# One queue for the prologue's loads, and an output projection by whole units, in a hybrid decoder step on eight cores

**Profile.** One profiled execution on the slowest core, in us unless ns is written; L12 is line 12 of the kernel. 1 busy time (PEld: TensorE's weight loads), 2 busy tenths in 40 slices (PEclk: granted clock), 3 DMA queues, 4 the chain that ended last, 5 costly groups with the idle time before them and its releaser, 6 DMA issues.

```text
span 946.5 us, 14439 instructions; the slowest of 8 cores (934.7 to 946.5 us)
## 1 busy us (share of the span) xinstructions
PE 897.1 (95%) x4864; PEld 457.2 (48%) x4864; DVE 442.9 (47%) x725; ACT 258.2 (27%) x504; POOL 103.8 (11%) x201
## 2 busy tenths in 40 slices
PE   1599989999999999999999999999989999999996
PEld 1253556665456456545654444444434444444442
DVE  4455746665562532343236765556563241242236
ACT  2435243422142212202224452332132101101122
POOL 1210011200120000100012100121020000000002
PEclk9998999999999999999999999999999999999998
DMA  6881663263870962373566797225484471372403
GB/s 139 210 174 19 132 111 57 34 134 70 173 124 23 179 155 55 72 164 80 106 99 163 185 247 125 47 47 100 84 145 78 83 128 27 64 134 45 89 23 156
DMA packets 57991, 101.29 MB, mean 107 GB/s; under 512 B 42079, under 2 KB 42736, under 8 KB 50608
## 3 DMA queue, kind: packets, MB, share of 16 engines
q0 software_dynamic: 8784, 60.99, 36.1%
q1 hardware_dynamic: 48542, 38.72, 16.0%
q10 hardware_dynamic: 594, 0.68, 0.4%
HBM read 140.57 MB, written 11.40 MB: 161 GB/s over the span
## 4 chain that ended last, share of the span: by engine, by line
PE 89%; DMA 5%; DVE 2%; issue 2%; ACT 2%; POOL 1%; SPq 0%; DVEq 0%; ACTq 0%; POOLq 0%
PE ps L447 85%; DMA ring<-w_a 2%; PE ps L544 1%; DMA xres<-xp 1%; DVE R L344 1%; DMA xres<-xs 1%; ACT R L340 1%; DMA hT<-R 1%; PE ps L748 1%; ACT R L338 0%; PE ps L729 0%; DVE xres L348 0%; PE ps L749 0%; PE ps L712 0%; POOL stat L344 0%
## 5 line engine op out<-in xcount | busy, mean ns | idle before, releaser
L447 PE MATMUL ps<-hT,ring 128*128 128x512 bf16 (+3 forms) x2728 | 515.0, 346 | 12.9 <-DMA ring<-w_a 8.2
L447 PEld LDWEIGHTS ps<-hT,ring 128*128 128x128 bf16 x2728 | 263.6, 98 | 245.6 <-issue 19.8
L338 ACT ACTIVATE sgt<-ps 128x512 f32<-128x512 f32 (+3 forms) x217 | 115.2, 533 | 441.1 <-PE ps L447 381.1
L447 PE MATMUL ps<-ring,R 128*128 128x512 bf16 (+1 forms) x1020 | 222.5, 379 | 1.6 <-DVE R L344 1.6
L344 DVE TENSOR_TENSOR R<-ps,sgt 128x384 bf16<-128x384 f32 (+2 forms) x110 | 66.4, 604 | 235.6 <-PE ps L447 227.9
L447 PEld LDWEIGHTS ps<-ring,R 128*128 128x128 bf16 (+1 forms) x1020 | 100.7, 99 | 120.4 <-issue 3.1
L344 DVE TENSOR_TENSOR xres<-xres,ps 128x512 f32<-128x512 f32 (+1 forms) x102 | 69.7, 686 | 66.2 <-PE ps L447 66.0
L340 ACT ACTIVATE R<-xres 128x1024 bf16<-128x1024 f32 (+2 forms) x44 | 45.6, 1037 | 110.7 <-DVE xres L348 51.2
L447 PE MATMUL ps<-ring,hT 128*128 128x512 bf16 (+1 forms) x280 | 69.0, 403 | 5.4 <-DMA ring<-w_a 3.0
L447 PE MATMUL ps<-R,ring 128*128 128x384 bf16 (+2 forms) x320 | 71.0, 345 | 0.0
L205 POOL DMA_DIRECT2D ring<-w_f x34 | 18.6, 549 | 320.9 <-PE ps L447 319.4
(11 more groups left out here) (94 smaller groups left out, 434.8 us busy)
## 6 DMA issues: line engine op xcount, KB each, us to landing
ring<-w_f POOLq DMA_DIRECT2D x30, 1024.0 KB, 10.1
ring<-w_a POOLq DMA_DIRECT2D x24, 1024.0 KB, 10.1
xres<-xp SPq DMA_DIRECT2D x16, 512.0 KB, 14.1
y_p<-xres SPq DMA_DIRECT2D x15, 512.0 KB, 2.9
R<-xp SPq DMA_DIRECT2D x8, 512.0 KB, 5.5
ring<-w_f POOLq DMA_DIRECT2D x4, 768.0 KB, 8.7
R<-sgla SPq DMA_DIRECT2D x2, 1024.0 KB, 12.3
gss<-R SPq DMA_DIRECT2D x8, 256.0 KB, 5.1
```

Source lines behind the costliest of these rows:

```text
L338: T.op('act', lambda e: e.activation(out=out, in_=in_, func=func, scale=scale, bias=bias), reads=rd, writes=wr)
L447: return [(lambda e, k=k: e.matmul(out, lhsT=lw(k), rhs=rx(k), start=(k == 0), stop=(k == K - 1))) for k in range(K)]
```

**Starting point.**

| what | value |
|---|---|
| median of 3 runs | 945.72 us (945.27 to 947.89) |
| the profiled execution's own time | 947.75 us |
| span of its slowest core (core 7) | 946.5 us; the other cores 934.7 to 944.4 us |
| TensorE (PE) busy | 897.1 us, 95% |
| VectorE, ScalarE, Pool busy | 442.9, 258.2, 103.8 us |
| PE by fortieths of the span (tenths) | 1599989999999999999999999999989999999996 |
| granted PE clock in the same slices | 9998999999999999999999999999999999999998 |
| a 1 MB slab from issue to landing, median | 10.1 us |

**Reference program.**

```python
h = _rmsnorm(x, g_mix)
u, q, k, v, og, zr, ga, gb = jnp.split(h @ w_in, IN_SPLIT_IDX, axis=-1)
pool_out, new_buf = _pool_mix(u, pool_buf, start_pos, w_pool_group, pool_scale)   # trailing windows 2/4/8/16
y_a = pool_out @ w_pool_proj
loga = jax.nn.log_sigmoid((zr @ w_gk_up + b_gk).astype(f32)) / GLA_TAU
o, new_S = _gla(qh, kh, vh, loga, gla_S.astype(f32), seg_lens)                     # gated linear attention
o = o * lax.rsqrt(jnp.mean(o * o, axis=-1, keepdims=True) + EPS) * g_gla_norm.astype(f32)
o = o * jax.nn.silu(og.reshape(B, T, GLA_HEADS, GLA_DV).astype(f32))
y_b = o.reshape(B, T, GLA_WIDTH).astype(x.dtype) @ w_gla_proj
merged = jax.nn.sigmoid(ga) * y_a + jax.nn.sigmoid(gb) * y_b
x = x + merged @ w_out
h2 = _rmsnorm(x, g_ffn)
gate, up = jnp.split(h2 @ w_ffn_in, 2, axis=-1)
x = x + (jax.nn.silu(gate) * up) @ w_ffn_out
```

**Patch.** The loads of the prologue that stood on SP's queue, and the broadcast of `g_mix` on ScalarE's, all go to Pool's queue, in a fixed order, with the four slabs between them and without the waits on other loads; the export copy `pbh` moves behind the loop. Six smaller things change with it: the zeroing covers rows 0 to 31 of unit S alone; the pooling windows stand later in the order behind the first loop; the transposes at the end of the sample's recurrence step move from step `sB1` to step `sR`; the output projection does both halves of a unit before the next unit, S last, and releases both slabs at the end; the first FFN group of the first pass takes its third slab after two blocks of the first two; the group's order in the second pass stays.

```diff
--- before.py
+++ after.py
@@ -368,7 +368,7 @@
         slabs += [('f', 0), ('f', 1), ('f', 2), ('g', 0), ('g', 1)] + [('f', j) for j in range(3, 15)]
     sl = {'issued': 0, 'done': [False] * len(slabs), 'next': 0, 'limit': 1}
 
-    def slab_topup(after=()):
+    def slab_topup():
         while sl['issued'] < min(len(slabs), sl['limit']):
             j = sl['issued']
             if j - NRING >= 0 and not sl['done'][j - NRING]:
@@ -383,7 +383,7 @@
                 dst, src = ring[i][:, 0:3072], w_f2[x]
             else:
                 dst, src = ring[i][:, :], sgla.rearrange("p s c v -> p (s c v)")
-            T.dma('pool', f'd_ring{i}', [(dst, src)], reads=after, writes=[dst])
+            T.dma('pool', f'd_ring{i}', [(dst, src)], writes=[dst])
             sl['issued'] += 1
 
     def next_slab(kind, x):
@@ -406,12 +406,12 @@
     def ucol(u):
         return (SC, SR, 8) if u == 'S' else (u * 128, 128, u)
 
-    def load_x(p, u, after=()):
+    def load_x(p, u, q='sp'):
         if u == 'S':
-            T.dma('sp', 'd_x8', [(xres[0:16, 8, :], meta[:, :]), (xres[32:96, 8, :], xs[:, :])], writes=[xres[0:96, 8, :]])
+            T.dma(q, 'd_x8', [(xres[0:16, 8, :], meta[:, :]), (xres[32:96, 8, :], xs[:, :])], writes=[xres[0:96, 8, :]])
         else:
             t0 = p * PT + u * 128
-            T.dma('sp', f'd_x{u}', [(xres[:, u, :], xp[t0:t0 + 128, :])], reads=after, writes=[xres[:, u, :]])
+            T.dma(q, f'd_{q}{u}', [(xres[:, u, :], xp[t0:t0 + 128, :])], writes=[xres[:, u, :]])
 
     def nstat(xt, jk, r, us):
         col = stat[:, us * 8:us * 8 + 8]
@@ -460,27 +460,34 @@
         pe(mmK(b, r, n, lambda k: src[:, k, c0:c0 + r], rk, K), [rg, src[:, 0:K, c0:c0 + r]], [banks[b][:, :]])
         return banks[b][0:r, 0:n]
 
-    T.dma('pool', 'd_wz', [(wz[:, :], w_z[:, :])], writes=[wz[:, :]])
+    def more_slab():
+        sl['limit'] += 1
+        slab_topup()
+
+    mset(xres[0:32, 8, :], 0.0)
     mset(negh[:, :], -0.5)
     act(stat[0:1, 7:8], negh[0:1, 0:1], AF.Square)
-    mset(xres[0:SR, 8, :], 0.0)
-    load_x(0, 'S')
     T.dma('act', 'd_id', [(cs[:, 0:128], cst[:, 0:128])], writes=[cs[:, 0:128]])
-    T.dma('act', 'd_gm', [(gmix_bc[:, :], g_mix.partition_broadcast(128))], writes=[gmix_bc[:, :]])
-    load_x(0, 0)
-    load_x(0, 1)
-    slab_topup(after=[xres[0:SR, 8, :]])
-    for u in range(2, 8):
-        load_x(0, u, after=[ring[0][:, :]])
+    load_x(0, 'S', 'pool')
+    T.dma('pool', 'd_gm', [(gmix_bc[:, :], g_mix.partition_broadcast(128))], writes=[gmix_bc[:, :]])
+    load_x(0, 0, 'pool')
+    slab_topup()
+    for u in range(1, 6):
+        load_x(0, u, 'pool')
+    more_slab()
+    for u in range(6, 8):
+        load_x(0, u, 'pool')
+    T.dma('pool', 'd_cs', [(cs[:, 128:NCS], cst[:, 128:NCS])], writes=[cs[:, 128:NCS]])
     T.dma('act', 'd_wgk', [(wgk_s[:, :], w_gk[:, :])], writes=[wgk_s[:, :]])
     T.dma('act', 'd_ps', [(pscale_c[:, :], pscale[:, :])], writes=[pscale_c[:, :]])
     T.dma('act', 'd_gn', [(gn_bc[:, :], g_gn.partition_broadcast(128))], writes=[gn_bc[:, :]])
-    T.dma('sp', 'd_cs', [(cs[:, 128:NCS], cst[:, 128:NCS])], reads=[xres[:, 7, :]], writes=[cs[:, 128:NCS]])
-    T.dma('sp', 'd_hi', [(hist[0:120, 0, :], spool[0:120, :]), (hist[0:120, 1, :], spool[120:240, :])],
-          writes=[hist])
-    T.dma('sp', 'd_ws', [(gffn_bc[:, 0:864], wsd[:, 0:864]), (ws3[:, :], wsd[:, 864:1152])],
+    T.dma('pool', 'd_wz', [(wz[:, :], w_z[:, :])], writes=[wz[:, :]])
+    more_slab()
+    T.dma('pool', 'd_hi', [(hist[0:120, 0, :], spool[0:120, :]), (hist[0:120, 1, :], spool[120:240, :])], writes=[hist])
+    T.dma('pool', 'd_ws', [(gffn_bc[:, 0:864], wsd[:, 0:864]), (ws3[:, :], wsd[:, 864:1152])],
           writes=[gffn_bc[:, 0:864], ws3[:, :]])
-    T.dma('sp', 'd_pbh', [(pbh[:, :, :], spool.rearrange("(s r) c -> s r c", r=15)[:, 4:15, :])])
+    T.dma('pool', 'd_wpg', [(wpg_b[:, :], w_pg[:, :])], writes=[wpg_b[:, :]])
+    more_slab()
     cpy(ident_b[:, :], cs[:, C_ID:C_ID + 128])
     mset(Sf[:, :, :], 0.0)
     mset(zrT[:, :], 1.0)
@@ -767,11 +774,13 @@
                     slab_release(ssb['j'])
                     oTs = uTM[:, 0:384]
                     act(oTs, p1[:, 0:384], AF.Copy)
+
+            def sR():
+                if isS:
+                    oTs = uTM[:, 0:384]
                     pe([(lambda e, h=h: e.matmul(bo[0:96, h * 128:(h + 1) * 128], lhsT=oTs[:, h * 96:(h + 1) * 96],
                                                  rhs=cs[:, C_ID:C_ID + 128], start=True, stop=True)) for h in range(4)],
                        [oTs, cs[:, C_ID:C_ID + 128]], [bo[:, :]])
-
-            def sR():
                 sq = sqb[0:r, :]
                 act(sq, bo[0:r, :], AF.Square, scale=DV ** -0.5)
                 T.op('dve', lambda e: e.tensor_reduce(out=gcol[0:r, 0:4], in_=sq.rearrange("p (h v) -> p h v", h=4), op=ALU.add, axis=AX.X),
@@ -804,9 +813,6 @@
             for i in range(nu + 3):
                 if i < nu:
                     n1s(i)
-                if i in (5, 7, 8):
-                    sl['limit'] += 1
-                    slab_topup()
                 if 1 <= i <= nu:
                     n1a(i - 1)
                 if 2 <= i <= nu + 1:
@@ -823,28 +829,28 @@
             uproj(ru, 'A', 3)
             sl['limit'] = len(slabs)
             slab_release(j_v)
-            T.dma('pool', 'd_wpg', [(wpg_b[:, :], w_pg[:, :])], writes=[wpg_b[:, :]])
+            T.dma('sp', 'd_pbh', [(pbh[:, :, :], spool.rearrange("(s r) c -> s r c", r=15)[:, 4:15, :])])
             pS, pA, pB = prep('S'), prep('A'), prep('B')
             pS[0]()
-            windows('A', 3)
             uproj(ru, 'B', 0)
             pS[1]()
             pA[0]()
+            windows('A', 3)
             uproj(ru, 'B', 1)
             pS[2]()
             pA[1]()
+            pB[0]()
+            windows('B', 0)
+            uproj(ru, 'B', 2)
             pS[3]()
+            pA[2]()
+            pB[1]()
+            windows('B', 1)
+            uproj(ru, 'B', 3)
+            pA[3]()
+            pB[2]()
             upool_s1(ru)
-            windows('B', 0)
-            pA[2]()
-            pB[0]()
-            uproj(ru, 'B', 2)
-            windows('B', 1)
-            pA[3]()
-            pB[1]()
-            uproj(ru, 'B', 3)
             slab_release(j_u)
-            pB[2]()
             pB[3]()
             j_og, rog = next_slab('a', 2)
             og_all(rog, [lambda: upool_s2(0), lambda: (upool_s2(1), windows('B', 2)), lambda: upool_s2(2),
@@ -960,11 +966,9 @@
             ps = tm(rg[:, :], lambda k: w[:, k, :], u, src=merged)
             xh = xres[0:r, us, half * 512:(half + 1) * 512]
             stt(xh, ps, 0.5, xh, ALU.mult, ALU.add)
-        for u in units:
+        for u in list(range(8)) + (['S'] if has_s else []):
+            c0, r, us = ucol(u)
             oproj(u, 0, r0)
-        slab_release(j0)
-        for u in units:
-            c0, r, us = ucol(u)
             oproj(u, 1, r1)
             nstat(xres[0:r, us, :], hb_of(u), r, us)
             prev.append(u)
@@ -972,6 +976,7 @@
                 v = prev.pop(0)
                 n2a(v)
                 norm_t(hb_of(v), v)
+        slab_release(j0)
         slab_release(j1)
         n2a(prev[0])
         norm_t(hb_of(prev[0]), prev[0])
@@ -1074,13 +1079,14 @@
                     for j in subs[-1][5]:
                         slab_release(j)
             if nf < 8:
-                for blk in cols:
-                    for (sub, ns, wgt, wup, rr, js) in subs:
-                        for _ in ffn_blk(blk, wgt, wup, rr, sub, ns):
-                            tick()
-                        if blk == cols[-1]:
-                            for j in js:
-                                slab_release(j)
+                seq = [(0, 0), (1, 0), (0, 1), (1, 1), (2, 0), (2, 1)] if has_s else [(0, 0), (0, 1), (1, 0), (1, 1)]
+                for bi, k in seq:
+                    (sub, ns, wgt, wup, rr, js) = subs[k]
+                    for _ in ffn_blk(cols[bi], wgt, wup, rr, sub, ns):
+                        tick()
+                    if bi == len(cols) - 1:
+                        for j in js:
+                            slab_release(j)
             uorder = list(range(8)) + (['S'] if has_s else [])
             if last and has_s:
                 while sideq:
```

**Estimate beforehand.** TensorE, 95% busy, was taken to bound the kernel, so its standing time pays: 7 (loads) + 3 (windows) + 5 (whole-unit projection) = 15 us, giving 930.7, predicted as 931 us, range 923 to 940.

**After the run.** Run time went down by 1.7%.

The kernel after takes 930.04 us (929.21 to 930.31, 4 runs), the kernel before 945.71 us (945.27 to 947.89): a ratio of 0.9828, 95% interval 0.9811 to 0.9845. It is faster by 1.7%.

A forecast was written before the change was run, and what follows sets the result against it.

The forecast's parts named there:

- the prologue's loads: Prologue: one queue in order of need brings the second slab's first use from 47.20 to near 40; 7 us saved, between 5 and 11.
- the pooling windows: Behind the gate chain: moved windows remove most of TensorE's 2.1 us standing in 70 to 80 and some low clock; 3 us.
- the output projection by whole units: Around output projection: waits for hT (4.3 us), projection start (1.6) and sqb (1.3) should go; 7 us, 5 counted.
- 32 to 36 had been expected: Prologue: the second weight slab, issued before the last two x tiles, was expected near 32 to 36, before TensorE asks for it.
- The price: Prologue: Pool issues about 22 transfers first, so its first statistic falls near 19.6 instead of 11.4, first projection near 23 to 24.
- The strongest way to the slow side: Prologue: Pool's queue fills and blocks until near 40, second slab's first use at 60; 952 us; chance of slower 0.06.
- The loop's pace: First loop: its first five units take about 16 us without a gap, so the second slab's first use comes near 40.
- The third slab: FFN, both halves: loaded later, with 14 us or more of FFN ahead against about 10 us landing; no cost.
- TensorE's 1.3 us for the tile `sqb`: Sample's recurrence: TensorE's 1.3 us wait for sqb should go, part of the 7 us of which 5 were counted.

**Why the prediction was right, and where its steps were off.**

The prediction was 931 us: 7 us from the prologue's loads, 3 us from the pooling windows, which stand later in the order, and 5 us from the output projection by whole units. The measured time is 930.04, a gain of 15.7 us. Two causes of about equal size carry it. With the new loads alone the kernel took 938.3 us (ratio 0.9921), with everything but the loads 937.3 us (0.9904); together the ratio is 0.9828. The first cause is the end of the holds in the prologue; the second is the order behind the first loop, where TensorE's waits of 5.6 to 5.9 us around the output projection are gone, and about 2 us ahead of it.

**The main cause in the prologue: loads that had been held back are issued at once.** Before, the loads waited for one another: the first weight slab (1 MB) for the rows of unit S (meta and sample tokens), the x tiles (128 prompt tokens each) from the third on for the first slab, and the second slab for step 5 of the first loop; on core 7, the slowest, Pool issued it at 34.13 us. One core of each neighbouring pair was late, and there the DMA engines were busy only 0.63 to 0.87 of the time from 20 to 40 us. Core 7's TensorE then stood 8.18 us for the second slab, and ran behind that at a granted clock of 0.50, the lower of its two levels (1.2 and 2.4 GHz): 32 matmuls took 2.72 us, now 1.52. In the kernel after, the DMA engines of all cores are busy all the time from 20 to 50 us, and every core uses the slab at 35.3 to 38.7 us without a wait. With only the second slab's hold taken away, the kernel took 942.97 us (0.9978): the wait for the slab, 4.1 to 8.2 us, went, and one of 5.5 to 6.8 for an x tile still held came in its place. With no holds but two queues it took 931.92 us. So it is mainly the holds, and not their being on one queue, that the change removed; the one queue is worth 1.9 us by the medians, which the intervals don't tell from nothing. The small changes that came with the loads (the shorter zeroing, the move of `g_mix`) were not taken apart.

**The loads: 7 us forecast, 7.3 measured, in part by luck.** The prediction subtracted within the slowest core's trace: the first use of the second slab from 47.2 to 40 us. On that core it moved by 8.8 us, to 38.4; on core 0, the earliest before, by 0.7. (The slab landed at 35.7 us on core 3 and at 37.2 on core 7; 32 to 36 had been expected.) A kernel's time is that of its slowest core, and before the change one core of each neighbouring pair was 5.7 to 8.2 us behind the other at this slab, which the prediction never looked at. With the loads alone all eight cores use it at 35.1 to 38.3, and end between 930.1 and 936.5 us, instead of 934.7 to 946.5. Levelling the cores is not enough by itself: with only the second slab's hold taken away they were level too, at 40.6 to 43.6, and the time fell by 2 us. The rest came as all cores got earlier.

The gap grew along the chain of holds. Pool issued the first slab at 9.1 to 10.1 us on the early cores and at 10.6 to 11.9 on the late ones, the second at 28.9 to 30.6 and at 32.5 to 34.1. The Trainium skill says on the page "HBM Reference", section "Specifications (TRN2)", that the memory is shared between pairs of cores, and each gets about its share when both stream. The pattern of one late core in each of the pairs 0/1, 2/3, 4/5 and 6/7 agrees with that. But from 20 to 30 us the two cores of a pair moved 483 to 512 GB/s together before, and 563 to 605 after, so these rows don't show the memory at its limit in that stretch. Why one core of a pair falls behind first, the runs don't show.

**The price, of the right size and put down to the wrong engine.** The price of issuing everything first is a later first projection. The prediction had Pool, which also computes the norm statistics, busy with issuing until 19.6, at 0.78 us an issue (0.24 of it idle time between the two issues it was read from), and the first projection at 23 to 24. The 22 issues stood 0.53 us apart on average, and the first statistic came at 14.87. The first projection came at 22.7 to 26.0 all the same: on core 3, the slowest after, ScalarE waited until 23.09 for the second x tile, x1, whose square stands in its order ahead of the copy that the projection needs. With x1 ahead of the first slab the projection started at 21.4 to 22.7 on five cores and at 25.1 to 25.5 on three, now waiting for the slab. TensorE then stood 1.4 to 2.4 us behind a later x tile, and the time stayed at 929.0 us. So the data sets the pace of the prologue, not Pool.

**Nor did Pool's queue block.** The strongest way to the slow side, 952 us, was that Pool's queue holds only some transfers. It took all 22 without a stall, 2.90 to 14.8, with four slabs of 1 MB and eight x tiles of 0.5 MB among them.

**The loop's pace was better than the sum.** The loop's first five units were put at 16 us; on core 3 they took 12.75, from 25.08 to 37.83. Before, TensorE stood 2.42 us ahead of the second unit on core 7, and that unit's eight matmuls took 3.57 us. After, no stand comes there, and they took 2.00 us, the next ones 1.89. The granted clock reads 1.00 in this stretch of both cores, so the rows don't tell this difference by the clock.

**The windows: 3 us were forecast, and about 2 are in the traces.** The pooling windows and the end of the sample's recurrence step stand later in the order. From unit S's gate rank projection, behind the first loop, to the output projection the kernel with new loads and old order took 165.2 us (mean of the cores), and with windows and recurrence step moved as well 163.2. The time of the two kernels doesn't show it, 938.3 and 938.65, as the second loses 2 us again at the second pass's transposes. But everything without the loads gave 8.3 us, some 2 us more than the projection's waits, which fits.

**The projection by whole units: 5 us were counted of 7, and the traces have 5.6 to 5.9 less up to 1.3.** TensorE's waits of 1.6 us at its start (for the sample unit's tile), 1.1 at the first pass's end and 2.9 to 3.2 at the second pass's (for transposes by DMA) are gone; up to 1.3 us for the third slab came. Undoing it together with the new FFN order, and keeping the rest, cost 8.6 us, as its DMA transposes then took 3.9 to 6.0 us instead of 3, which isn't explained.

**Two steps that did not hold.** The third slab of the feed-forward part (FFN) was to cost nothing, with 14 us of FFN ahead of it against about 10 us of landing. On four cores TensorE waits 0.60 to 1.27 us for it in the second pass. The 14 us are there (64 matmuls, 13.98 us), but the slab is issued 3.3 us into them, as its place in the ring is freed only with the whole projection and Pool issues it behind the last unit's norm statistics; it then took 8.7 to 11.7 us to land. The new order of the first FFN group covers the first pass alone, and there nothing waits. Core 3 after the change, timeline:

```profile
694.47 1.18 POOL L205 DMA_DIRECT2D ring<-w_f  x2
```

```profile
691.13 13.98 PE L447 MATMUL ps<-hT,ring 128*128 128x512 bf16 x64
706.13 27.79 PE L447 MATMUL ps<-hT,ring 128*128 128x512 bf16 x128 [1.03 <-DMA ring<-w_f]
```

And TensorE's 1.3 us for the tile `sqb` in the sample's recurrence, counted as gone, became a wait of 1.1 us, while on three cores the sample's pooling began to wait 1.8 us on the same tile.

**What to carry to other kernels.**

In a prologue bound by loads, look at the DMA share ahead of a compute engine's stand: where it is below 1.0 (0.70 here, 20 us ahead of the stand of 8.18 us), a load that is needed may be held back, and one hold taken away may only show the next. A chain of holds may also widen a small lag between cores: here the late cores were 1.8 us behind on average at the first slab's issue, 3.7 at the second's and 6.5 at its use. Read all cores before sizing a gain: the slowest core's wait is the kernel's only as far as its neighbours are slow with it. A projection by whole units hides the norm behind it and its transposes, but it frees its slabs later: look where the next slab is first used.

**What the runs showed of the hardware.**

Loads on two queues run side by side: with x on SP's queue and the slabs on Pool's, the first slab landed 21.0 us after its issue on core 3, against 16.4 with all on Pool's queue, though it then had fewer loads ahead of it on its own queue. The first projection waited 3.5 to 4.9 us for it on the eight cores, and started at 24.9 to 27.5 us. The Trainium skill, page "DMA: Bandwidth & Descriptors", section "Queues, rings and completion order", says that each DMA engine goes round the queues that have work, packet by packet; the trace agrees as far as it goes.

A transpose by DMA of one 128x1024 tile, ahead of the second pass's FFN, landed 3.0 to 3.6 us after its issue in the kernel with the new loads alone, and 3.9 to 6.0 in the one with the windows and the recurrence step moved as well, in stretches with the same instructions. A bound that rests on such a time is worth some 2 us either way.
